# Output projections of even chunks moved into the next odd step; weight slabs and norm rows issued at other places

### What does this kernel compute?

```python
proj = x @ w_in                          # 1024 -> 3608
q, k, v = silu(causal_short_conv(...))   # delta-rule heads
# per chunk of 64: solve with a unit lower triangle, then update the state
uw = triangular_solve(lower, rhs, left_side=True, lower=True)
o_dn  = head_rms_norm(gated_delta_rule_chunked(q, k, v, g, beta)) * silu(dn_z)
o_gla = head_rms_norm(gla_chunked(gq, gk, gv, log_f)) * silu(g_z)
y = concat(o_dn, o_gla) @ w_out          # 1024 -> 1024
x = layer_norm(ALPHA * x + y, ln_g, ln_b)
```

### Which lines change?

The output projection of an even chunk (`OP0`, `OP1` in its own step) becomes `EP0`, `EP1` in the following odd step, one after the first projection of the keys and one after the products with `zb`; the transposes of `og` come last in the even step. With it VectorE's residual and statistics of the even chunk move into the odd step, `norm` of that chunk moves behind `og_D`, `state` behind `ag_of`, GpSimd's `row_scale` behind the squares `sqs`, and the eviction of PJ1 goes from VectorE to ScalarE. The slabs are issued in other steps, the norm rows of a layer after the V exchange, and the zero fill of `wd` uses rows of 1024 elements in place of 64.

```diff
@@ -66,12 +66,12 @@
     main, tok, pre1, pre2, keys, turn = stages(it)
     if it % 2 == 0:
         a = (("PJ0", pre1), ("PJ1", pre1), ("Z", tok), ("CV0", pre1), ("PJ2", pre1), ("CV1", pre1),
-             ("PJ3", pre1), ("VG", tok), ("XT", turn), ("ZG", tok), ("OP0", main), ("OP1", main))
+             ("PJ3", pre1), ("VG", tok), ("XT", turn), ("ZG", tok))
         tb = (("CUM", pre1), ("KHT", main), ("OGT", main))
         i0 = (("PP", pre1), ("KK", pre1))
         i1 = (("PP", pre1), ("KK", pre1))
     else:
-        a = (("PJ0", keys), ("PJ1", keys), ("CV0", keys), ("Z", tok), ("CV1", keys), ("PJ2", pre2), ("PJ3", pre2),
+        a = (("PJ0", keys), ("EP0", main), ("PJ1", keys), ("EP1", main), ("CV0", keys), ("Z", tok), ("CV1", keys), ("PJ2", pre2), ("PJ3", pre2),
              ("GR", keys), ("VG", tok), ("CV2", pre2), ("CV3", pre2), ("XT", turn), ("ZG", tok), ("GT", keys),
              ("OP0", main), ("OP1", main))
         tb = (("KTR", pre2), ("QSUM", pre2), ("KHT", main), ("KSUM", keys), ("OGT", main), ("VTR", pre2))
@@ -310,8 +310,9 @@
             params(gain[:], gain_d)
             params(convw[:].rearrange("p l n j -> p (l n j)"), conv_d)
             e.wait_ge(S["state_zero"], 1)
-            for half in range(2):
-                e.dma_start(out=wd_rows(half), in_=xy_rows(half)).then_inc(S["w_zero"], 16)
+            zeros = XY16[:].rearrange("p x c h j -> p (x c h j)")
+            e.dma_start(out=bass.AP(wd_d.tensor, 0, [[1040, 128], [1, 1024]]), in_=zeros).then_inc(S["w_zero"], 16)
+            e.dma_start(out=bass.AP(wd_d.tensor, 1024, [[1040, 128], [1, 16]]), in_=zeros[:, 0:16]).then_inc(S["w_zero"], 16)
             for it in range(FIRST, LAST + 1):
                 main, tok, pre1, pre2, keys, turn = stages(it)
                 n = it
@@ -323,12 +324,6 @@
                     if layer(n):
                         e.wait_ge(S["stored%d" % (n % 2)], 16 * ((n - NCH) // 2 + 1))
                     e.dma_start(out=xr[:, n % 2, :], in_=src[c * 128:(c + 1) * 128, :]).then_inc(S["xr_in%d" % (n % 2)], 16)
-                if n % NCH == 0 and main:
-                    l = layer(n)
-                    if l:
-                        e.wait_ge(S["ln_done"], NCH * l)
-                    e.dma_start(out=lng[:], in_=lng_d[l].partition_broadcast(128)).then_inc(S["ln_in"], 16)
-                    e.dma_start(out=lnb[:], in_=lnb_d[l].partition_broadcast(128)).then_inc(S["ln_in"], 16)
                 if pre1:
                     b = it // 2 + 1
                     e.wait_ge(*emptied("i0", "KK", it))
@@ -340,6 +335,12 @@
                     e.wait_ge(S["v_out"], 32 * (b + 1))
                     e.dma_start(out=Vq[:].rearrange("q (j i) -> q j i", j=16),
                                 in_=bass.AP(vd_d.tensor, 0, [[2064, 64], [128, 16], [1, 16]])).then_inc(S["vq_in"], 16)
+                if n % NCH == 0 and main:
+                    l = layer(n)
+                    if l:
+                        e.wait_ge(S["ln_done"], NCH * l)
+                    e.dma_start(out=lng[:], in_=lng_d[l].partition_broadcast(128)).then_inc(S["ln_in"], 16)
+                    e.dma_start(out=lnb[:], in_=lnb_d[l].partition_broadcast(128)).then_inc(S["ln_in"], 16)
                 o = n - 1
                 if 0 <= o < NU:
                     dst = x1_d if layer(o) == 0 else y_d
@@ -552,18 +553,18 @@
                         stepped(e.tensor_copy(out=Wq[:, 1:240:34], in_=Vq[:, 1:240:34]))
                         join_pairs()
                         if it == -2:
-                            load_w(0, VG_)
-                            load_w(0, ZG_)
+                            load_w(0, Z_)
+                            load_w(0, V_)
                         if it == 12:
-                            e.wait_ge(*a_filled("PJ1", 11))
-                            load_w(1, K_)
+                            e.wait_ge(*a_filled("PJ3", 12))
+                            load_w(1, Q_)
+                            load_w(1, GQK_)
+                        if it == 16:
+                            load_w(1, WO1_)
                         if it == 14:
                             e.wait_ge(*a_filled("Z", 14))
                             load_w(1, Z_)
                         join(4)
-                        if it == 14:
-                            e.wait_ge(*a_filled("VG", 14))
-                            load_w(1, VG_)
                         join(8)
                         e.tensor_copy(out=Xq[:], in_=q_ap(Wq, 256, 0, [[1, 16], [16, 16]])).then_inc(S["sol_ready"], 1)
                 else:
@@ -577,7 +578,6 @@
                         ins.then_inc(S["vmask_ready"], 1)
                     if keys:
                         halo_out("PJ1", it)
-                    row_scale(c - 1)
                     if pre2:
                         e.wait_ge(*a_read("CV1", it - 1))
                         e.wait_ge(*filled("tb", "KSUM", it - 2))
@@ -592,21 +592,21 @@
                         if k:
                             e.wait_ge(*filled("tb", "QSUM", it))
                         tt(sqs[:], kT[:], kT[:], ALU.mult).then_inc(S["sqk_ready"], 1)
+                    row_scale(c - 1)
                     if it > FIRST:
                         load_x(it + 7)
-                    if it == -3:
-                        load_w(0, V_)
-                        load_w(0, Z_)
                     if it == -1:
                         e.wait_ge(S["xy_in"], 32)
+                        load_w(0, VG_)
+                        load_w(0, ZG_)
                         load_w(0, WO0_)
                         load_w(0, WO1_)
-                    if it == 13:
-                        e.wait_ge(*a_filled("PJ3", 12))
-                        load_w(1, Q_)
-                        load_w(1, GQK_)
+                    if it == 11:
+                        e.wait_ge(*a_filled("PJ1", 11))
+                        load_w(1, K_)
                     if it == 15:
                         e.wait_ge(*a_filled("ZG", 14))
+                        load_w(1, VG_)
                         load_w(1, ZG_)
                     if pre2:
                         halo_out("PJ2", it)
@@ -640,7 +640,6 @@
                         e.wait_ge(*a_filled("OP0", 15))
                         load_w(1, WO0_)
                         e.wait_ge(*a_filled("OP1", 15))
-                        load_w(1, WO1_)
 
         def pe_prog(e):
             def mm(out, lhsT, rhs, start=True, stop=True):
@@ -704,10 +703,11 @@
                     ins = e.transpose(bank[:, kc * 128:(kc + 1) * 128], xa[:, x5 % 3, kc * 128:(kc + 1) * 128], ident_bf[:])
                 ins.then_inc(a_sem("XT", it, "filled"), 1)
 
-            def out_proj(it, half):
-                name = "OP%d" % half
-                e.wait_ge(*emptied("tb", "OGT", it))
-                e.wait_ge(*w_loaded(layer(it), WO0_ + half))
+            def out_proj(it, half, c):
+
+                name = ("OP%d" if c == it else "EP%d") % half
+                e.wait_ge(*emptied("tb", "OGT", c))
+                e.wait_ge(*w_loaded(layer(c), WO0_ + half))
                 a_free(name, it)
                 bank = a_bank(name, it)
                 for kc in range(KC):
@@ -935,13 +935,10 @@
                         token_major("VG", it, VG_)
                     if turn:
                         turn_x(it)
-                    if main:
-                        og_turn(c)
                     if tok:
                         token_major("ZG", it, ZG_)
                     if main:
-                        out_proj(it, 0)
-                        out_proj(it, 1)
+                        og_turn(c)
                 else:
                     b, k = (it + 1) // 2, (it + 3) // 2
                     if main:
@@ -950,6 +947,7 @@
                         e.wait_ge(*a_read("XT", 2 * k - 4))
                         pj(it, 0, k, K_, 0)
                     if main:
+                        out_proj(it, 0, c - 1)
                         z_of(c)
                     if pre2:
                         bank_free("tb", "KTR", it)
@@ -964,6 +962,7 @@
                         cross(it, 1, "QK", lambda h: qT[:, b % 2, h, 128:256])
                     if main:
                         s_and_o2(c)
+                        out_proj(it, 1, c - 1)
                     if keys:
                         conv(it, 0)
                     if tok:
@@ -1039,7 +1038,7 @@
                     if pre2:
                         w_of(it, 0)
                     if main:
-                        out_proj(it, 0)
+                        out_proj(it, 0, c)
                     if pre2:
                         bank_free("tb", "VTR", it)
                         e.wait_ge(*a_read("CV3", it))
@@ -1049,7 +1048,7 @@
                     if pre2:
                         w_of(it, 1)
                     if main:
-                        out_proj(it, 1)
+                        out_proj(it, 1, c)
 
         def act_prog(e):
             def act(out, in_, func, **kw):
@@ -1158,16 +1157,18 @@
```

(35 more changed lines are left out.)

### What does the profiler show before the change?

How to read it: one execution, slowest core, us unless ns; L and a number is a source line. 1 busy time by engine, 2 the same in 40 slices (tenths; PEclk the granted TensorE clock), 3 DMA queues, 4 the chain that set the end, 5 groups by cost and what they waited for, 6 DMA issues and landing times.

```text
span 1235.1 us, 34420 instructions; the slowest of 8 cores (1206.9 to 1235.1 us)
## 1 busy us (share of the span) xinstructions
PE 992.3 (80%) x12159; PEld 723.7 (59%) x12240; DVE 616.6 (50%) x1227; ACT 539.6 (44%) x1459; POOL 502.6 (41%) x1031
## 2 busy tenths in 40 slices
PE   3727889898988888897887967899898989888773
PEld 2615566666766666665655645566666766675541
DVE  2401555546464645556265453555646463655544
ACT  1402536363545445363442632636363544436241
POOL 4260442618162533527236243361717162442511
PEclk9868989999999999899798997999999998999886
DMA  7967131312113131315829443131312212131310
GB/s 102 160 98 123 29 83 33 95 30 74 36 45 78 44 83 47 83 29 106 131 54 171 66 90 83 46 83 29 83 45 65 48 42 70 38 75 38 74 35 35
DMA packets 136388, 85.76 MB, mean 69 GB/s; under 512 B 88448, under 2 KB 123424, under 8 KB 136224
## 3 DMA queue, kind: packets, MB, share of 16 engines
q1 hardware_dynamic: 112688, 56.17, 17.8%
q0 software_dynamic: 23536, 27.38, 15.7%
HBM read 83.13 MB, written 27.79 MB: 90 GB/s over the span
## 4 chain that ended last, share of the span: by engine, by line
PE 43%; issue 14%; POOL 13%; DMA 12%; ACT 12%; DVE 4%; SPq 1%; POOLq 0%; ACTq 0%; DVEq 0%
PE A L647 26%; PE I L647 12%; POOL s L365 8%; DMA XY<-wd 5%; DMA wd<-Xq 3%; ACT ET L1056 3%; ACT L1056 3%; ACT gA L1056 2%; DVE xr L1254 2%; DMA vd<-V 2%; DMA w<-w_in 1%; PE RO L647 1%; ACT oT L1056 1%; PE TB L647 1%; ACT og L1056 1%
## 5 line engine op out<-in xcount | busy, mean ns | idle before, releaser
L647 PE MATMUL A<-xT,w 128*128 128x256 bf16 (+1 forms) x2176 | 285.8, 288 | 39.3 <-DMA w<-w_in 13.8
L647 PEld LDWEIGHTS A<-xT,w 128*128 128x128 bf16 (+1 forms) x2176 | 213.4, 102 | 85.6 <-issue 47.0
L647 PE MATMUL A<-w,xT 128*128 128x512 bf16 x689 | 174.0, 395 | 14.7 <-issue 7.0
L647 PE MATMUL A<-w,oT 128*128 128x512 bf16 x510 | 120.9, 386 | 6.8 <-ACT zG L1056 2.7
L647 PEld LDWEIGHTS A<-w,xT 128*128 128x128 bf16 x768 | 72.4, 101 | 83.7 <-issue 18.3
L647 PE MATMUL A<-raw,dgw 128*128 128x256 f32 x768 | 119.3, 298 | 2.6 <-issue 0.7
L647 PEld LDWEIGHTS A<-raw,dgw 128*128 128x128 f32 x768 | 100.9, 192 | 9.9 <-issue 4.4
L365 POOL TENSOR_TENSOR rs<-vv,mhalf 128x4 f32<-128x4 f32 x64 | 89.2, 1393 | 9.2
L1496 DVE TENSOR_TENSOR_SCAN gB<-keep,gA 128x512 f32<-128x512 bf16 x16 | 19.7, 1230 | 145.3 <-ACT gA L1056 145.3
L1254 DVE SCALAR_TENSOR_TENSOR xr<-xr,A 128x512 f32<-128x512 f32 x64 | 43.5, 679 | 96.7 <-PE A L647 96.7
L1056 ACT ACTIVATE raw<-A 128x512 fp32r<-128x512 f32 x48 | 29.6, 618 | 140.9 <-PE A L647 140.9
(11 more groups left out here) (182 smaller groups left out, 2119.7 us busy)
## 6 DMA issues: line engine op xcount, KB each, us to landing
xr<-x SPq DMA_DIRECT2D x32, 512.0 KB, 5.4
w<-w_in POOLq DMA_DIRECT2D x14, 1024.0 KB, 15.8
xa<-x POOLq DMA_DIRECT2D x32, 256.0 KB, 4.4
vd<-V SPq DMA_DIRECT2D x32, 256.0 KB, 2.6
XY<-wd SPq DMA_DIRECT2D x32, 256.0 KB, 5.1
x<-xr SPq DMA_DIRECT2D x16, 512.0 KB, 3.2
y<-xr SPq DMA_DIRECT2D x16, 512.0 KB, 3.0
w<-w_out POOLq DMA_DIRECT2D x4, 1024.0 KB, 14.5
```

What stands on the lines that cost most here:

```text
L647: return e.matmul(out, lhsT=lhsT, rhs=rhs, start=start, stop=stop)
```

### How fast was the old version?

| what | value |
|---|---|
| time, median of 3 runs | 1236.53 us (1230.17 to 1239.81) |
| profiled execution | 1236.66 us; span of its slowest core (core 4) 1235.1 us |
| span of the 8 cores | 1206.9 to 1235.1 us, mean granted clock 0.918 to 0.941 |
| busy, core 4 | PE 992.3, DVE 616.6, ACT 539.6, POOL 502.6 us |
| chain that ended last | PE 43%, issue 14%, POOL 13%, DMA 12%, ACT 12%, DVE 4% |
| issue of `Vq<-vd`, steps 10, 12, 14, 16, 18 | 479.66, 548.92, 631.04, 724.51, 790.55 us |
| waits of PE, 400 to 800 us | for `sqs` of POOL 22.3 us in 4, for `XY<-wd` 4.7 us in 4, for a slab `w` 5.9 us in 1 |
| `vd<-V`, issue to landing | median 2.6 us over 32 |
| first block of POOL's solve, step 10 | begins at 487.90 us |

### What was expected?

It took steady pairs as bound by a loop of TensorE, POOL's norm scales and solve, and XY through DRAM, not TensorE alone. Terms 11 + 4 + 2 + 5 - 4 + 2 = 20 us off 1236.5 gave 1217, 8 in 10 between 1203 and 1236.

### What happened to the run time?

New time over old: 0.9953, so close to no change.

The changed kernel takes 1225.51 us (median of 20 runs) where the kernel before takes 1231.48 us (20 runs beside it). The ratio is 0.9953, 95% interval 0.9935 to 0.9971: about 6 us faster, where 20 us were forecast, from 1236.5 to 1217 us. The profiled execution took 1227.33 us; its slowest core is core 4 with a span of 1225.8 us.

What follows compares the result with a forecast made beforehand.

Steps and rivals of the forecast that it cites:

- The layer-1 slabs: Layer 1's slab loads: 4 us gained in step 14's solve, 2 at slab K, 4 lost at VG in step 15.
- Slab K: The 5.9 us wait of TensorE for slab K goes, mostly in slack: 2 us gained.
- Step 14's solve: From Vq to its end, 26.9 us where 21.2 is usual, loses one slab issue and its wait: 4 us gained.
- The steady pairs: Moving 3.6 us of matmuls and an earlier sqs only lengthens TensorE's idle time before XY: 0 us.
- The rival to the slower side: norm on VectorE between XY's first joins and the L32Y copy, exposed in 15 odd steps: 42 us, 1259 us; slower by over 1%: 0.08.
- The norm rows: In step 16 they no longer hold back the V store, so the solve begins earlier: 11 us gained.
- The start: V store no longer runs beside two slab loads: 8 us gained, 3 returned when TensorE meets VG, 5 net.
- The end: In the last stretch TensorE no longer waits for the turned og: some 2 us gained.

### Why was the prediction wrong, and where it was right?

The measured ratio is 0.9953 (0.9935 to 0.9971), 6 us off 1231.48 us. The forecast was 20 us off, to 1217 us: right in direction, more than three times too large. That the measured 1225.51 us lies within the forecast's 1203 to 1236 us says little for it, as the kernel before is itself 5 us faster over 20 runs than the 1236.5 us it was reckoned from. The main cause of the small outcome: the places that the change gives to layer 1's weight slabs cost about 11 us of the 17 that the rest of it gains. With layer 1's slabs put back the changed kernel runs at 0.9861 (0.9803 to 0.9918) of the kernel before. Slab VG is the largest part that was found: with VG alone put back it runs at 0.9893 (0.9839 to 0.9946). The sizes are rough: the intervals together leave 4 to 19 us for all the slabs and 0.5 to 14 us for VG. That VG matters is seen in the traces: all eight cores of the changed kernel wait for it (6.1 to 13.7 us, 9.8 in the mean), none does with VG put back, and the stretch that holds the wait, from the issue of `XY<-wd` in step 15 to the V store of step 16, falls from 53.5 to 42.8 us. The change issues VG in step 15, behind GpSimd's squares, at 668.47 us of the slowest core; it lands 14.90 us later; TensorE, whose program has its projections in a fixed order, stands for 13.7 us. The first line of the changed kernel is the matmuls that the wait ends at; the other two are the stretches of the wait and behind it, busy us (instructions) of PE, PEld, DVE, ACT and POOL, then granted clock, DMA share and GB/s:

```profile
684.00 3.19 PE L646 MATMUL A<-w,xT 128*128 128x512 bf16 x7 [13.72 <-DMA w<-w_in]
```

```profile
670.00:684.00 14.00, 0.28 (x19) 0.30 (x14) 2.50 (x2) 1.74 (x11) 3.35 (x5) 0.62 1.02 158
684.00:700.00 16.00, 15.54 (x180) 10.02 (x181) 2.89 (x10) 9.51 (x19) 1.10 (x6) 0.90 0.34 75
```

In 14 us TensorE worked 0.28. The wait also costs behind it: the granted clock is 0.62 in its stretch, and the seven matmuls that follow take 3.19 us where seven of the same form take 1.67 at full clock, so they run near the lower level of 1.2 GHz in place of 2.4. The Trainium skill, "TensorE: Matmul & The Clock Gate", the part on the clock gate, says that the array falls to half its clock when it idles and comes back once it is busy; the trace agrees with these two durations.

Point by point:

- **The layer-1 slabs, the step that failed.** The forecast had 4 us gained in step 14's solve, 2 us gained at the wait for slab K and 4 us lost at VG, together 2 us gained. Measured together: about 11 us lost. At VG it took the issue to be 12 us ahead of the use and the load to last 15.8, so a wait of 4; the wait is 9.8 us in the mean of the cores. The load was about as long as forecast (14.90 us on the slowest core); the 12 us were wrong. They are the distance of the kernel before, where GpSimd issues slab ZG at this place at 667.94 us and TensorE begins its products with VG at 679.70:

```profile
663.72 0.19 POOL L365 TENSOR_TENSOR vv<-ssq,qn 128x4 f32<-128x4 f32 x1
...
667.94 0.91 POOL L383 DMA_DIRECT2D w<-w_in  x1
...
679.70 1.67 PE L647 MATMUL A<-w,xT 128*128 128x512 bf16 x7 [0.16 <-issue]
```

  In the changed kernel TensorE is ready for VG at 670.28 (684.00 - 13.72), 1.8 us behind the issue. In the mean of the eight cores the distance from this issue to TensorE's being ready falls from 11.6 to 3.5 us. Counted from the end of step 14's solve (GpSimd's copy `Xq<-Wq`), the issue comes 4.5 us later (10.7 to 15.2 us behind it) and TensorE is ready 3.6 us sooner (22.3 to 18.7). The later issue is seen in GpSimd's timeline of the changed kernel (start us, us, what, [idle before <-releaser]), with the line of ScalarE that it hangs on last:

```profile
658.47 0.31 POOL L446 CAST raw<-zero 128x6 fp32r<-128x6 f32 x2
663.28 0.20 POOL L366 TENSOR_TENSOR vv<-ssq,qn 128x4 f32<-128x4 f32 x1 [4.51 <-ACT og L1055]
...
668.47 1.78 POOL L384 DMA_DIRECT2D w<-w_in  x2 [0.25 <-issue]
```

```profile
661.28 0.62 ACT L1079 CAST S_bf<-S 128x512 bf16<-128x512 f32 x1 [2.96 <-DVE S L1284]
```

  The change puts VectorE's `state` behind `ag_of`; ScalarE copies that state before it squares the outputs, GpSimd's norm scale needs the squares, and the slab issues stand behind it in GpSimd's order. In the kernel before that norm scale began without idle time; here GpSimd stands 4.5 us ahead of it. The new order alone (the changed kernel with zero fill, norm rows and all slabs as before) has this delay too and takes as long as the kernel before; it matters only where a slab that is needed at once hangs on it. That TensorE is ready sooner comes at least in part with the slab's own move: where VG still loads in step 14, TensorE is ready 22.5 us behind the solve with the new order alone (7.5 us behind this issue) and 20.6 us with VG alone put back in the changed kernel (5.6). That the load itself slows TensorE's way there is an inference.
- **Slab K.** Here 2 us were to be gained in slack. In the kernel with the new order alone TensorE waits 14.35 us for K on the slowest core where it waited 5.95, and steps 10 to 14 take 151.5 us where they took 143.6: the output projection that had filled the time of the load was moved behind the projection that needs the slab. Moving K one pair earlier removes this wait, but steps 10 to 14 of the changed kernel still take 151.5 us: 74.0 in the pair where K now loads (68.0 before), 77.5 in the next (75.6 before). And with all slabs of layer 1 put back the wait for K is there again, about 12 us on every core, and these steps take 150.6 us. So moving K gained nothing that is seen.
- **Step 14's solve.** Forecast 4 us shorter with one slab issue and its wait gone; `Vq` to the end of the solve went from 27.2 to 26.0 us, a gain of 1.2. The two slabs that are now issued within step 12's solve make that one longer, from 24.4 to 25.9 us, so the two solves together gain nothing.
- **The steady pairs.** Forecast 0, by the argument that the moved projection stands ahead of the same wait for XY before and after. Right within the noise: the new order alone measures 1.0002 (0.9965 to 1.0038), and steps -2 to 10 take 418.7 us after and 418.9 before. TensorE's waits for the squares don't get shorter there, though: on the slowest core TensorE waits 9.1 us for them before and 12.7 after between 130 and 480 us, 16.3 and 20.0 from 800 us on. Its waits for XY stay at 4.5 and 4.6 us, then 4.1 and 4.4. That the steps take no longer with it is measured; why is not shown.
- **The rival to the slower side**, the row norm exposed between the joins of the solve, would have cost 42 us. Right to put it low: with the new order alone nothing of the kind shows.
- **The norm rows.** Forecast 11 us; alone, moved behind the V exchange in the kernel before, they measure 0.9930 (0.9905 to 0.9955), 8.6 us. The queue no longer holds the V store back, but the store then runs beside the loads of the two output slabs and the exchange takes 11.7 us in place of 7.7, which the forecast didn't have. In the profiled executions 4 us of the gain are seen at this place, so part of the 8.6 stays unexplained. The Trainium skill, "DMA: Bandwidth & Descriptors", the rules for kernel authors, says that DMAs of different issuers run on the same 16 engines and interleave; the trace agrees, since in the changed kernel the exchange takes 3.8 us with WO1 loaded later and 11.6 us with WO1 loaded beside it.
- **The start.** Forecast 5 us; alone (only layer 0's slabs and the zero fill changed in the kernel before) it measures 0.9934 (0.9901 to 0.9968), 8.1 us, and the lead of 9.3 us at step -2 is kept. The 3 us that VG was to take back there didn't come back: TensorE of the changed kernel waits 5.3 us for the slab in step -1, but the kernel before stood 3.5 us at the same matmuls.
- **The end.** Forecast 2 us gained; the last stretch takes 104.8 us after and 103.8 before, so nothing.

The terms about close: 14 us are missing against the forecast, of them 13 in the layer-1 slabs (2 gained forecast, 11 lost measured), 2.4 in the norm rows, 2 at the end, less 3 more gained at the start.

Left open: how the 11 us divide beyond VG, if the other 4 are real: the intervals with VG alone and with all of layer 1 put back overlap. WO1 has no part that can be measured (with WO1 alone put back 0.9956, 0.9926 to 0.9987). K, Q and GQK were not put back by themselves.

### What carries over to other kernels?

A load's trigger and its use sit on different engines, and a change can move both although its new order alone measures the same: here 11.6 us from trigger to use became 3.5, as the trigger came 4.5 us later and the use 3.6 us sooner. Place slab loads last, on the timeline that the rest of the change leaves. And where work is moved that fills nothing in the steady state, look for the few steps where it did fill something, here the load of slab K.

### What did the runs show of the hardware?

TensorE can stand between two matmuls of one group with no semaphore between them while a slab is loading. In step 11 of the changed kernel it does so in the middle of eight matmuls on the squares, with slab K loading (198 GB/s, DMA share 0.82 from 512.9 to 516.8 us):

```profile
514.35 0.19 PE L646 MATMUL TB<-ones_bf,sqs 128*128 128x1 bf16 x2
516.52 0.32 PE L646 MATMUL TB<-ones_bf,sqs 128*128 128x1 bf16 x6 [1.98 <-issue]
516.77 1.96 PE L646 MATMUL I<-ET,V 64*64 64x64 f32 x16
```

The sixteen small matmuls behind the gap take 1.96 us, the same ones of the kernel before 1.14, and the granted clock from 516.8 to 530 us is 0.63. The gap hangs on the slab: with K issued in step 11 (the changed kernel, and the same with VG or with WO1 put back) it stands between the second and the third of these eight matmuls on 21 of 24 cores, 0.2 to 2.9 us long; with K issued in step 12 (all of layer 1's slabs put back, and the new order alone) it stands there on none of 16, though TensorE's program is the same. The stretch from the XY issue to the V store takes 45.1 us in this pair (mean of the cores) where it takes 40.9 with layer 1's slabs put back; how much of that is the gap is not shown. The Trainium skill, "Runtime: NRT & Kernel Launch", the section on instruction fetch, says that each engine streams its instructions by DMA in blocks of 16 KiB. The instruction queue of this profile agrees on the size: 105 packets, 1.72 MB. That the gap is such a block coming late beside the slab is an inference; it would fit a gap that is always at the same instruction.
